# Expert weights taken as pairs of column blocks, with DMA rows of 4 and 8 KB

**Profiler page.** The page is one execution under the profiler, slowest core; times in us unless marked ns, Lnnn a source line. Parts: engine busy times, 40 slices in busy tenths (PEclk is TensorE's granted clock), DMA queues, the critical chain, the costliest instruction groups (busy, mean ns, idle before and its releaser), DMA issues.

```text
span 1648.0 us, 25523 instructions
## 1 busy us (share of the span) xinstructions
PE 1587.0 (96%) x9510; PEld 1373.8 (83%) x9510; DVE 1338.0 (81%) x1459; ACT 978.6 (59%) x899; POOL 88.5 (5%) x126
## 2 busy tenths in 40 slices
PE   7999999999999999999999999999999999999993
PEld 6897999999989887888888888888888888888882
DVE  5973777676677577989889989989989989989986
ACT  1223454443543446777777777777777777777772
POOL 3020000000102001000000000000000000000012
PEclk9999999999999999999999999999999999999997
DMA  7552645546455246999999999999999999999991
GB/s 196 152 138 86 183 148 164 175 148 198 132 134 153 99 148 242 368 390 338 365 393 336 363 391 339 363 391 338 361 392 339 364 385 336 369 393 331 361 390 40
DMA packets 212527, 450.34 MB, mean 273 GB/s; under 512 B 23480, under 2 KB 27560, under 8 KB 212446
## 3 DMA queue, kind: packets, MB, share of 16 engines
q1 hardware_dynamic: 206046, 436.23, 74.9%
q0 software_dynamic: 4336, 11.21, 2.8%
q10 hardware_dynamic: 2080, 2.01, 0.4%
HBM read 443.42 MB, written 4.09 MB: 272 GB/s over the span
## 4 chain that ended last, share of the span: by engine, by line
PE 85%; DVE 7%; ACT 3%; issue 2%; DMA 1%; POOL 1%; SPq 0%; ACTq 0%; DVEq 0%; POOLq 0%
PE bank L1690 83%; PE bank L1693 3%; DVE piece_lo L1048 2%; DVE ssm L1048 1%; ACT piece_hi L786 1%; DMA r_all<-in_b_glu_dram 1%; ACT ssm L825 0%; DVE r_all L1048 0%; DVE wide L1452 0%; DVE scr L1048 0%; DMA xrow<-token_rows,ssm 0%; POOL ssm L758 0%; DMA piece<-in_w_proj_b_dram 0%; DVE r_all L1398 0%; DVE m_lo L1048 0%
## 5 line engine op out<-in xcount | busy, mean ns | idle before, releaser
L1048 DVE TENSOR_TENSOR w_lo<-weights,w_hi 128x2048 fp32r<-128x2048 f32 x337 | 766.6, 2289 | 86.1 <-ACT w_hi L987 81.1
L987 ACT ACTIVATE w_hi<-weights 128x2048 fp32r<-128x2048 f32 x337 | 647.0, 1920 | 195.8 <-PE bank L1690 186.3
L1690 PE MATMUL bank<-w_hi,xg_hi 128*128 128x512 f32 x896 | 355.7, 397 | 2.3 <-DVE xg_lo L1048 1.4
L1690 PE MATMUL bank<-w_hi,xg_lo 128*128 128x512 f32 x896 | 350.0, 391 | 0.0
L1690 PE MATMUL bank<-w_lo,xg_hi 128*128 128x512 f32 x896 | 349.0, 390 | 0.0
L1048 DVE TENSOR_TENSOR piece_lo<-piece,piece_hi 128x1024 fp32r<-128x1024 f32 x126 | 150.6, 1221 | 79.4 <-ACT piece_hi L786 78.4
L786 ACT ACTIVATE piece_hi<-piece 128x1024 fp32r<-128x1024 f32 x126 | 129.8, 1055 | 119.3 <-PE bank L1690 75.5
L1690 PEld LDWEIGHTS bank<-w_hi,xg_hi 128*128 128x128 f32 x896 | 168.3, 188 | 37.8 <-DVE w_lo L1048 2.5
L1690 PEld LDWEIGHTS bank<-w_hi,xg_lo 128*128 128x128 f32 x896 | 168.1, 188 | 36.4
L1690 PEld LDWEIGHTS bank<-w_lo,xg_hi 128*128 128x128 f32 x896 | 168.6, 188 | 33.2
L1690 PE MATMUL bank<-w_hi,hidT_hi 128*128 128x512 f32 x448 | 176.6, 394 | 0.0
(11 more groups left out here) (302 smaller groups left out, 2013.3 us busy)
## 6 DMA issues: line engine op xcount, KB each, us to landing
weights<-in_w_moe_gate_dram SPq DMA_DIRECT2D x113, 1024.0 KB, 7.0
weights<-in_w_moe_up_dram SPq DMA_DIRECT2D x112, 1024.0 KB, 7.5
weights<-in_w_moe_down_dram SPq DMA_DIRECT2D x112, 1024.0 KB, 6.9
piece<-in_w_in_dram SPq DMA_DIRECT2D x48, 512.0 KB, 4.3
piece<-in_w_ffn_gate_dram SPq DMA_DIRECT2D x22, 512.0 KB, 4.7
piece<-in_w_ffn_up_dram SPq DMA_DIRECT2D x22, 512.0 KB, 3.7
piece<-in_w_ffn_down_dram SPq DMA_DIRECT2D x22, 512.0 KB, 3.8
piece<-in_w_out_dram SPq DMA_DIRECT2D x16, 512.0 KB, 4.3
```

The lines of the kernel that those rows point to most:

```text
L987: act.activation(w_hi[s % PAIRS][:, :], ring_slot[:, :], ACT.Copy).then_inc(w_hi_ready, 1)
L1048: return dve.tensor_tensor(out, a, b, op)
L1690: signals(pe.matmul(out, lhsT, rhs, start=start, stop=stop, skip_group_check=True), signal)
```

**Starting point.**

- median of 3 runs: 1652.9 us (1650.24 to 1653.19)
- profiled execution: 1649.71 us, span 1648.0 us
- mean granted TensorE clock: 0.984
- TensorE matmul busy: 1587.0 us (96%)
- VectorE busy: 1338.0 us (81%)
- ScalarE busy: 978.6 us (59%)
- `w_lo` on VectorE: x337, 2289 ns each
- `w_hi` on ScalarE: x337, 1920 ns each
- expert weights, issue to landing: 7.0 us gate, 7.5 us up, 6.9 us down (1024 KB each)
- DMA packets: 212527, 450.34 MB

**Task.**

```python
D_MODEL = 1024
N_EXPERTS = 8
D_FF_EXPERT = 7 * D_MODEL // 2          # 3584

def swiglu(x, wg, wu, wd):
    return (jax.nn.silu(x @ wg) * (x @ wu)) @ wd

def moe_swiglu(x, w_router, b_router, wg, wu, wd):
    logits = x.astype(f32) @ w_router.astype(f32) + b_router.astype(f32)
    top_val, top_idx = lax.top_k(logits, TOP_K)
    top_w = jax.nn.softmax(top_val, axis=-1)
    gates = jnp.einsum('blk,blke->ble', top_w, jax.nn.one_hot(top_idx, N_EXPERTS, dtype=f32))
    out = jnp.zeros(x.shape, f32)
    for e in range(N_EXPERTS):
        out = out + gates[..., e:e + 1] * swiglu(x, wg[e], wu[e], wd[e]).astype(f32)
    return out.astype(x.dtype)
```

**Change tried.** The blocks of hidden columns are taken in pairs: (0,1), (2,3), (4,5) and 6 alone. A gate or up slot of a pair is 256 rows of the weight by 1024 columns (rows of 4 KB in DRAM) where it was 512 rows by 512 columns (2 KB). A down slot is still 256 rows by 1024 columns, but partition p now takes the rows 2p and 2p+1, which lie next to each other (8 KB); the transposes of a hidden tile therefore pick every second of 256 columns. A pair has four gate slots, then four up slots, then the four down slots of the pair before. The silus, hidden tiles and their splits come in twos. The scatter stays behind the second slot of a pass, which is now amid the gate slots of a pair. The gathered rows of the next pass are split two slots earlier for ScalarE and VectorE, PSUM banks are dealt out anew, and one small product behind the last pass is gone. The number of slots (42), their bytes and the products are the same.

```diff
+PASS_COLS = [range(f, min(f + 2, NFC)) for f in range(0, NFC, 2)]
 PASS_SLOTS = []
-for _f in range(NFC + 1):
-    if _f < NFC:
-        PASS_SLOTS += [("gate", _f, 0), ("gate", _f, 1), ("up", _f, 0), ("up", _f, 1)]
-    if _f > 0:
-        PASS_SLOTS += [("down", _f - 1, 0), ("down", _f - 1, 1)]
+for _n in range(len(PASS_COLS) + 1):
+    if _n < len(PASS_COLS):
+        PASS_SLOTS += [(_what, PASS_COLS[_n], _h) for _what in ("gate", "up") for _h in range(2 * len(PASS_COLS[_n]))]
+    if _n > 0:
+        PASS_SLOTS += [("down", range(_f, _f + 1), _h) for _f in PASS_COLS[_n - 1] for _h in range(2)]
...
-PASS_TILES = [(("g", 0), "a", 0)]
-PASS_TILES += [(("scatter", _s), "d", (7, 6, 4, 5, 2, 3)[_s]) for _s in range(6)]
-PASS_TILES += [(("u", 0), "d", 1), (("spread",), "d", 7)]
-for _f in range(1, NFC):
-    PASS_TILES += [(("g", _f), "a", 2 * (_f % 2)), (("hT", _f - 1), "d", 6 + (_f - 1) % 2),
-                   (("u", _f), "d", 2 * (_f % 2) + 1)]
-    if _f == NFC - 3:
+PASS_TILES = []
+for _n, _fs in enumerate(PASS_COLS):
+    if _n == 0:
+        PASS_TILES += [(("scatter", _s), "d", (7, 6, 4, 5, 2, 3)[_s]) for _s in range(6)]
+    PASS_TILES += [(("g", _f), "a", _f % 2) for _f in _fs]
+    if _n > 0:
+        PASS_TILES += [(("hT", _f), "d", 6 + _f % 2) for _f in PASS_COLS[_n - 1]]
+    PASS_TILES += [(("u", _f), "d", 2 + _f % 2) for _f in _fs]
+    if _n == 0:
+        PASS_TILES += [(("spread",), "d", 7)]
+    if _n == len(PASS_COLS) - 2:
         PASS_TILES += [(("which",), "d", 6)]
-NEXT_ROWS = [(("gather", 0), "d", 2), (("gather", 1), "d", 3)]
+NEXT_ROWS = [(("gather", 0), "d", 1), (("gather", 1), "d", 3)]
...
+                    n = FCH * len(fs)
                     if what == "down":
-                        src = w["w_moe_down"][0][at, FCH * f + 256 * h:FCH * f + 256 * h + 256, :]
+
+                        src = w["w_moe_down"][0][at, FCH * fs[0] + 256 * h:FCH * fs[0] + 256 * h + 256, :]\
+                            .rearrange("a (p k) n -> p (a k) n", p=P)
                     else:
-                        src = w["w_moe_" + what][0][at, 512 * h:512 * h + 512, FCH * f:FCH * f + FCH]
-                    k = src.shape[1] // P
-                    sp.dma_start(ring[i][:, :].rearrange("p (k n) -> p k n", k=k),
-                                 src.rearrange("a (k p) n -> p (a k) n", p=P)).then_inc(landed[i], 16)
+                        m = P * SLOT // n
+                        src = w["w_moe_" + what][0][at, m * h:m * h + m, FCH * fs[0]:FCH * fs[0] + n]\
+                            .rearrange("a (k p) n -> p (a k) n", p=P)
+                    sp.dma_start(ring[i][:, :].rearrange("p (k n) -> p k n", k=src.shape[1]), src).then_inc(landed[i], 16)
...
-                    if s == PER_PASS - 2:
+                    if s == PER_PASS - 4:
                         for n in range(2):
                             gathered_hi(n, pass_tile_in(act, ("gather", n), i))
+                    if s == PER_PASS - 2:
...
-                    what, f, h = PASS_SLOTS[s - 2]
-                    if (what, h) == ("gate", 1):
-
-                        wait_pass_emptied(act, ("u", (f - 2) % NFC), i, back=int(f < 2))
-                        act.activation(silu_e[f % 2], pass_tile_in(act, ("g", f), i)[:, :], ACT.Silu)\
-                            .then_inc(emptied["a"], 1)
-                        if f > 0:
-                            hidden_hi(f - 1)
-                    if (what, f, h) == ("up", 0, 1):
+                    what, fs, h = PASS_SLOTS[s - 2]
+                    if (what, h) == ("gate", 2 * len(fs) - 1):
+
+                        for f in fs:
+                            wait_pass_emptied(act, ("u", (f - 2) % NFC), i, back=int(f < 2))
+                            act.activation(silu_e[f % 2], pass_tile_in(act, ("g", f), i)[:, :], ACT.Silu)\
+                                .then_inc(emptied["a"], 1)
+                        if fs[0] > 0:
+                            for f in (fs[0] - 2, fs[0] - 1):
+                                hidden_hi(f)
+                    if (what, fs[0], h) == ("up", 0, 3):
...
-                    if s in (PER_PASS - 2, PER_PASS - 1):
-                        n = s - (PER_PASS - 2)
+                    if s in (PER_PASS - 4, PER_PASS - 3):
+                        n = s - (PER_PASS - 4)
                         gathered_lo(n, pass_tile_in(dve, ("gather", n), i), i + 1)
                     if s == 1:
                         output_lo(i)
@@ -1608,23 +1621,25 @@
                         scattered(i, (2, 3, 4, 5))
                     if s < 2:
                         continue
-                    what, f, h = PASS_SLOTS[s - 2]
-                    if (what, h) == ("gate", 1) and f > 0:
-                        hidden_lo(f - 1)
-                    if (what, h) == ("up", 1):
-                        wait_pass_emptied(dve, ("g", f), i)
-
-                        wait_pass_emptied(dve, ("hT", (f - 2) % NFC), i, back=int(f < 2))
-                        tt(hid_e[f % 2], silu_e[f % 2], pass_tile_in(dve, ("u", f), i)[:, :], ALU.mult)\
-                            .then_inc(emptied["d"], 1)
-                        if f == 0:
+                    what, fs, h = PASS_SLOTS[s - 2]
+                    if (what, h) == ("gate", 2 * len(fs) - 1) and fs[0] > 0:
+                        for f in (fs[0] - 2, fs[0] - 1):
+                            hidden_lo(f)
+                    if (what, h) == ("up", 2 * len(fs) - 1):
+                        for f in fs:
+                            wait_pass_emptied(dve, ("g", f), i)
+
+                            wait_pass_emptied(dve, ("hT", (f - 2) % NFC), i, back=int(f < 2))
+                            tt(hid_e[f % 2], silu_e[f % 2], pass_tile_in(dve, ("u", f), i)[:, :], ALU.mult)\
+                                .then_inc(emptied["d"], 1)
+                        if fs[0] == 0:
                             dve.wait_ge(spread_ready, i + 1)
                             dve.tensor_reduce(gslot, pass_tile_in(dve, ("spread",), i)[:, 0:T], AX.X, ALU.max)\
                                 .then_inc(emptied["d"], 1)
-                        if f == 2:
+                        if fs[0] == 2:
                             slots(pick, sel_of, i + 1, pick_ready)
-                        if f == NFC - 3:
+                        if fs[0] == 4:
...
-            def split_slot(what, f, h, i):
-
-                s = PASS_SLOTS.index((what, f, h))
+            def split_slot(what, fs, h, i):
+
+                s = PASS_SLOTS.index((what, fs, h))
                 pe.wait_ge(w_lo_ready, i * PER_PASS + (n_split + s + 1))
-                k = 2 if what == "down" else 4
+                k = 2 if what == "down" or len(fs) == 2 else 4
...
-                def products(name, f):
+                def products(name, fs):
                     what = {"g": "gate", "u": "up"}[name]
-                    ps = claim_in_pass((name, f), i)
-                    for h in range(2):
-                        wt = split_slot(what, f, h, i)
-                        for kk in range(4):
-                            k = 4 * h + kk
-                            mm_split(ps[:, :], (xg_hi[:, k, :], xg_lo[:, k, :]), (wt[0][:, kk, :], wt[1][:, kk, :]),
-                                     k == 0, k == KD - 1, filled if k == KD - 1 else None, kk == 3)
+                    n_k = 4 // len(fs)
+                    ps = [claim_in_pass((name, f), i) for f in fs]
+                    for h in range(2 * len(fs)):
+                        if fs[0] == 0 and name == "g" and h == 2:
+                            scatter(i)
+                        wt = split_slot(what, fs, h, i)
+                        for kk in range(n_k):
+                            k = n_k * h + kk
+                            for j in range(len(fs)):
+                                at = slice(512 * j, 512 * j + 512)
+                                mm_split(ps[j][:, :], (xg_hi[:, k, :], xg_lo[:, k, :]), (wt[0][:, kk, at], wt[1][:, kk, at]),
+                                         k == 0, k == KD - 1, filled if k == KD - 1 else None,
+                                         kk == n_k - 1 and j == len(fs) - 1)
                 def hidden_transposed(f):
                     wait_pass_emptied(pe, ("u", f), i)
                     ps = claim_in_pass(("hT", f), i)
                     for n in range(4):
-                        turn_over(ps[:, P * n:P * n + P], hid_e[f % 2][:, P * n:P * n + P], P, filled if n == 3 else None)
+
+                        rows = hid_e[f % 2][:, 256 * (n // 2):256 * (n // 2) + 256].rearrange("p (c k) -> p k c", k=2)
+                        turn_over(ps[:, P * n:P * n + P], rows[:, n % 2, :], P, filled if n == 3 else None)
...
-                for f in range(NFC):
-                    products("g", f)
-                    if f == 0:
-                        scatter(i)
-                    else:
-                        hidden_transposed(f - 1)
-                    products("u", f)
-                    if f == 0:
```

(29 more changed lines are left out.)

**After the run.** Change in run time: +0.57%.

The changed kernel takes 1661.56 us (median of 6 runs, 1657.39 to 1664.06) against 1651.57 us for the kernel before (6 runs, 1649.59 to 1653.38): a ratio of 1.0057 with a 95% interval of 1.004 to 1.0075. It is slower by 10.0 us, 0.6%.

The account below looks back on a forecast made before the run. TensorE was taken to pace the eight expert passes, 980 us of the 1648. New stalls of +1 to +2 us against -1 summed to zero within one or two microseconds: 1652.5 us, range 1645 to 1664.

Parts of the forecast that it names:

- TensorE paces the expert passes: In the eight expert passes TensorE is busy all of every window; a pass is about 122.5 us, eight are 980 us.
- no engine waits for a weight transfer: In the expert passes no wait is for a transfer, though DMA engines are 97 to 102% busy; longer rows take nothing off.
- the gain could at most be the wait that the kernel before had: TensorE's weight loads waiting for a VectorE half: longer DMA rows could give 1.1 us at most.
- the term for new stalls: Two silus and hidden tiles in a row may stall each expert pass 0.1 to 0.3 us, +1 to +2 us in all.
- ScalarE's silus and hidden tiles after a gate pair: Chain ahead of the next slot's split: about 0.6 + 1.2 + 1.92 + 2.29 us against 6.6 us of TensorE work.
- The way named for a slower end: Hidden-tile transposes load every second element; 224 loads at twice 0.148 us add 33 us, giving 1686 us; any slowing 0.24.

**Why the prediction was wrong.**

The forecast was no change, 1652.5 us; 1661.56 us lies inside its range of 1645 to 1664, but the kernel became slower by 0.57% (0.4 to 0.75), where 0.24 had been given to any slowing.

**What held.** It was said that TensorE paces the expert passes and that no engine waits for a weight transfer. With rows of 4 and 8 KB the DMA packets fell from 212527 to 148783, and nothing in the time followed: with the two stalls below taken out, and the long rows kept, the kernel took 1650.71 us against 1650.79 before. It was said too that the gain could at most be the wait that the kernel before had, about 1 us in all; no kernel that was run gained more.

**The main cause.** TensorE stalls at two new places in each of eight passes, both times for VectorE, and a pass went from 122.50 to 123.59 us. One: the up products of the first pair claim PSUM banks 2 and 3 together, and these are the last two that VectorE empties after the scatter; with the scatter tiles dealt to other banks a pass went from 123.59 to 123.12 us and the kernel to 1656.5. Two: after the up slots of the pair (2,3), VectorE now has two hidden products and the token selection ahead of the low half that TensorE waits for; with the selection built four slots later a pass took 122.96 us and the kernel 1654.41. With both edits a pass took 122.50 us, as before the change, and the kernel 1650.71, a ratio of 0.9996 (0.9984 to 1.0008). The two edits, each made alone, give 0.47 + 0.63 = 1.10 us a pass, against the 1.09 us to be explained, 8.7 us in all.

**The step that failed.** It was the term for new stalls, put at 0.1 to 0.3 us a pass, where 1.09 us were measured. It was worked out for one chain only, ScalarE's silus and hidden tiles after a gate pair, and even there it does not follow: that chain adds up to 0.6 + 1.2 + 1.92 + 2.29 = 6.0 us against 6.6 us of TensorE work in hand, which leaves 0.6 us to spare and no stall. No gap appears there in the changed trace. The two chains that broke were not worked out at all:

- The new deal of the PSUM banks was in the diff and got no term. Before, the fifth slot of a pass claimed only bank 2, the third of the four that VectorE empties at that point, and bank 3 followed two slots later. The pair of up tiles claims both at the fifth slot, so it waits for the fourth sum, which ends at 1028.95 us, while the last load ahead of the gap starts at 1028.30.
- VectorE's two hidden products in a row behind an up pair got no term either. A low half holds VectorE 2.29 us in every 2.72 us slot, so about 0.43 us is spare in each. TensorE begins the slot behind the up pair at 1068.67 - 2 x 2.72 = 1063.23 us. VectorE is then in the middle of a low half and starts the first product 1.86 us later, at 1065.09; 1.19 us of products, 0.78 us of selection and 2.27 us for the next low half bring that to 6.10 us, and TensorE's load starts 0.05 us behind it. It had 5.44 us of work in hand, and the difference is the gap of 0.71 us. In the kernel before, with one product less, the gap at the corresponding place was 0.12 us: the 0.60 us that a second product takes came out almost in full. The durations of these operations all stood in the trace of the kernel before, and its one wait of 0.2 us in each pass marked the place: there one hidden product and the selection had already used the slack up.

**The way named for a slower end** was the transposes reading every second column, at twice the time and 33 us. That price was more than 20 times too high. With the long down rows and the strided transposes alone a pass grew by 0.17 us, 1.4 us in all, and the kernel took 1652.54 us. A single such load is longer, 209 ns at the median in the changed kernel for the 139 ns before, but four of them and the product behind move on only 0.02 us later. The Trainium skill, SBUF — State Buffer (in the section Door 1: The DMA port swizzle), says that consecutive accesses to the same 16-byte line run at full bandwidth, so that float32 may be strided within it for nothing; the pace nearly agrees, the 209 ns of a single load do not, and the measurement decides.

With both edits a pass took 122.50 us nonetheless, and the timelines of the weight loads show why. From the last load ahead of the transposes to the sixteenth load of products behind them, TensorE takes 4.12 us in the kernel before (1025.48 to 1029.60), 4.14 us with the long down rows alone (1027.91 to 1032.05), and 4.62 us for two hidden tiles in a row with both edits (1046.45 to 1051.07):

```profile
1046.45 0.19 PEld L1705 LDWEIGHTS bank<-w_hi,xg_lo 128*128 128x128 f32 x1
1046.68 1.15 PEld L1708 LDWEIGHTS bank<-ident,ssm 128*128 128x128 f32 x8
1047.74 0.20 PEld L1705 LDWEIGHTS bank<-w_hi,xg_hi 128*128 128x128 f32 x1
...
1051.07 0.19 PEld L1705 LDWEIGHTS bank<-w_hi,xg_hi 128*128 128x128 f32 x1
```

Sixteen loads at 0.227 us are 3.63 us, so one hidden tile costs 0.49 us before and 0.51 us strided, but two in a row cost 0.99 us. The small wait at the selection, measured alike in the kernel before (1053.66 to 1057.32), costs 0.03 us, and it is gone with both edits. A pass before then pays 7 x 0.49 + 0.03 = 3.46 us, and one with both edits 3 x 0.99 + 0.51 = 3.48 us: taking the hidden tiles in twos wins back most of what their strided loads cost. This is read from the traces; no run tried it by itself.

**What is open.** The medians differ by 10.0 us and the passes by 8.7. The rest, 1.3 us, is within what the part ahead of the passes varies by: its work is the same, yet in the six profiles the first gathered rows were rounded between 635.03 and 639.90 us. With both edits that mark lay at 639.14 us and the profiled span was still 9.7 us shorter than the changed kernel's. The two kernels with one edit each lay 5.7 and 3.6 us above the kernel before, 9.3 us together, so most of the 10.0 us is accounted for. No run separates the rest.

**What to carry to other kernels.**

When work is put in pairs to get longer transfers, everything behind it comes in pairs too: work out, for each place, what the splitting engine has queued ahead of the next buffer against the work that the pacing engine has in hand, and do it for every engine in the chain, not for the one that looks idle longest. A wait of 0.2 us that recurs in every pass is worth little to remove, but it marks the place with no slack left: here 0.6 us added there widened the gap by 0.59 us. When two PSUM banks are claimed together, the wait is for the later of the two: give them the banks that come free first.

**What the runs showed that was not expected.**

- A weight load of 128 x 128 float32 from every second column lasts 209 ns where a contiguous one lasts 139 ns, but four of them in a row move the next load only from 0.56 to 0.58 us.
- After a gap of TensorE the second load starts 0.11 us after the first instead of 0.23. A gap of 0.55 us thus cost 0.47 us, one of 0.71 us cost 0.63.
- The indirect gather's issue on GpSimd took 2.99 us in the changed kernel for 0.97 us before, and its transfer 11.2 us to land for 7.3 us. Nothing waited for it. The traces suggest why: in the changed kernel it starts at 979.51, just after VectorE has begun the second of two low halves with no pause between them (979.36 to 981.65), and ends at 982.50, 0.85 us behind that low half. In the kernel before VectorE pauses from 964.42 to 965.07, and the issue starts in this pause, at 964.62. All six profiles show one picture or the other: 2.99 us in the four kernels with pairs, 0.97 us in the kernel before and in that with only the long down rows. Likewise the small GpSimd operation just ahead takes 2.00 us beside a low half, and took 0.19 us at 628.57, where VectorE ran none. No run tested this reading.
